# Half of the gate products on GpSimd in a decoder layer's expert stage, with more rows added before it

**Trace summary.** The page is one execution under the profiler, slowest core; times in us unless marked ns, Lnnn a source line. Parts: engine busy times, 40 slices in busy tenths (PEclk is TensorE's granted clock), DMA queues, the critical chain, the costliest instruction groups (busy, mean ns, idle before and its releaser), DMA issues.

```text
span 3491.3 us, 49094 instructions
## 1 busy us (share of the span) xinstructions
PE 3372.7 (97%) x18442; PEld 2834.6 (81%) x18442; DVE 2392.8 (69%) x4314; ACT 1149.0 (33%) x2180; POOL 1656.0 (47%) x1334
## 2 busy tenths in 40 slices
PE   7999999999999999999999996999999999999998
PEld 5666647779988888888899996999997877778886
DVE  2343312431169999848888973778777998999996
ACT  2222211321123333337777751222222222222222
POOL 0000001011134545458777776677765777745541
PEclk9999989999999999999999998999999999999999
DMA  6000023111134444445766786999999999999994
GB/s 232 0 0 0 9 86 139 34 55 37 43 100 142 142 145 145 138 143 174 199 204 190 236 243 216 388 382 385 379 340 355 338 343 331 355 362 367 374 352 156
DMA packets 396630, 720.90 MB, mean 206 GB/s; under 512 B 188192, under 2 KB 206120, under 8 KB 395368
## 3 DMA queue, kind: packets, MB, share of 16 engines
q1 hardware_dynamic: 158696, 411.44, 33.0%
q0 software_dynamic: 90112, 268.76, 20.9%
q10 hardware_dynamic: 147600, 37.75, 4.8%
HBM read 598.47 MB, written 120.34 MB: 206 GB/s over the span
## 4 chain that ended last, share of the span: by engine, by line
PE 74%; DVE 10%; DMA 7%; issue 5%; POOL 4%; ACT 1%; SPq 0%; ACTq 0%; DVEq 0%; POOLq 0%
PE ps L1353 48%; PE ps L476 13%; DVE ps L1835 4%; PE ps L1712 3%; DMA gate_in<-gates 3%; PE ps L1393 2%; POOL own_act L1763 2%; DVE vl L1796 1%; DVE act_in L1790 1%; DMA rows_a<-v_w,where 1%; PE ps L1369 1%; POOL rows_a L1777 1%; PE ps L470 1%; DMA xres<-x 1%; POOL rows_c L1777 1%
## 5 line engine op out<-in xcount | busy, mean ns | idle before, releaser
L1353 PE MATMUL ps<-xdh,uh 128*128 128x288 f32 x2304 | 681.9, 296 | 44.0 <-issue 43.4
L1353 PE MATMUL ps<-xdh,ul 128*128 128x288 f32 x2304 | 681.5, 296 | 0.0
L1353 PE MATMUL ps<-xdl,uh 128*128 128x288 f32 x2304 | 681.4, 296 | 0.0
L1763 POOL DMA_INDIRECT own_act<-hidden_of_own_tokens,where x512 | 563.0, 1100 | 166.8 <-issue 150.7
L1353 PEld LDWEIGHTS ps<-xdh,uh 128*128 128x128 f32 x2304 | 435.2, 189 | 45.6 <-issue 44.2
L1353 PE MATMUL ps<-xoh,uh 128*128 128x512 f32 x1152 | 452.8, 393 | 5.1 <-issue 4.8
L1353 PE MATMUL ps<-xol,uh 128*128 128x512 f32 x1152 | 449.1, 390 | 0.0
L1353 PE MATMUL ps<-xoh,ul 128*128 128x512 f32 x1152 | 448.4, 389 | 0.0
L1503 POOL TENSOR_TENSOR ul<-ur,uh 128x1024 fp32r<-128x1024 f32 x102 | 265.1, 2599 | 368.6 <-ACT uh L1411 368.6
L1353 PEld LDWEIGHTS ps<-xdl,uh 128*128 128x128 f32 x2304 | 435.3, 189 | 0.6
L1353 PEld LDWEIGHTS ps<-xdh,ul 128*128 128x128 f32 x2304 | 435.0, 189 | 0.0
(11 more groups left out here) (280 smaller groups left out, 6204.8 us busy)
## 6 DMA issues: line engine op xcount, KB each, us to landing
ur<-u_t SPq DMA_DIRECT2D x171, 512.0 KB, 4.4
vr<-v_w SPq DMA_DIRECT2D x128, 512.0 KB, 5.8
u_third<-u_t SPq DMA_DIRECT2D x85, 512.0 KB
gates<-gs ACTq DMA_DIRECT2D x9, 4096.0 KB, 29.2
hidden_after_gelu<-hid_f SPq DMA_DIRECT2D x128, 288.0 KB, 5.4
act_in<-hidden_after_gelu SPq DMA_DIRECT2D x128, 288.0 KB, 6.5
gate_in<-gates SPq DMA_DIRECT2D x128, 288.0 KB, 7.6
hidden_of_own_tokens<-hid_o SPq DMA_DIRECT2D x128, 256.0 KB, 2.2
```

What stands on the lines that cost most here:

```text
L1353: i = nc.tensor.matmul(ps[:, h_bank(g, k), 0:w], lhsT, rhs, start=(m == 0), stop=(m == len(parts) - 1))
L1763: e.indirect_dma_start(own_act[:, t, c:c + 1], None, hid_own, bass.IndirectOffsetOnAxis(ap=where[:, t, 1, c:c + 1], axis=0), element_offse ...
```

**Starting point.**

| what | value |
|---|---|
| median of three runs | 3487.41 us |
| profiled execution, its own time | 3494.12 us |
| its span | 3491.3 us |
| TensorE (PE) busy | 3372.7 us, 97% |
| VectorE (DVE) busy | 2392.8 us, 69% |
| GpSimd (POOL) busy | 1656.0 us, 47% |
| ScalarE (ACT) busy | 1149.0 us, 33% |
| 512 activation gathers (L1763) | 563.0 us |
| mean granted TensorE clock | 0.982 |

**Reference program.**

```python
eidx = jnp.take_along_axis(cidx, pos, axis=-1)
gate = jax.nn.softmax(sc, axis=-1)
act = jax.nn.gelu(jnp.einsum('thkd,td->thk', e_u[eidx], xt).astype(jnp.float32))
w = (gate * act).astype(xt.dtype)
return jnp.einsum('thk,thkd->td', w, e_v[eidx])
...
y_prompt = rms_norm(hp, norm_final_g)
```

**Patch.** Three things change. In the last blocks of the dense stage, 13 rows are added per 4 blocks instead of 12, so 17 row additions and gathers move ahead of the output stage; activation gathers are no longer caught up in one go but at most two per row. In the output stage the product of activations and gates of the odd blocks from 5 on (62 of 128) is made on GpSimd, in its stream of gathers, two rows ahead of the place where VectorE comes to the block. The final stores go through four buffers instead of two.

```diff
-    return early + late * 3
+    return early + late * 13 // 4
...
+POOL_BLOCKS = [b for b in range(QUAD + 1, PK, 2)]
+EXPERT_AT = (0, 2, 4, 7)
+def rows_before(b):
+    qd, j = b // QUAD - 1, b % QUAD
+    return max(ROWS1, rows_due_out(qd, EXPERT_AT[j] - 1))
...
-        for i in range(acts, LEAD):
-            act_fetched(e, i)
-        acts = LEAD
-        for i in range(rows):
-            for k in range(acts, ACTS_BY[i]):
+        left = list(POOL_BLOCKS)
+        for i in range(rows, PICKY * HK):
+            while left and rows_before(left[0]) + 2 <= i:
+                pool_gated(e, left.pop(0))
+            row_fetched(e, i)
+            for k in range(acts, min(acts + 2, ACTS_BY[i])):
                 act_fetched(e, k)
-            acts = max(acts, ACTS_BY[i])
-        for i in range(rows, PICKY * HK):
-            row_fetched(e, i)
-            for k in range(acts, ACTS_BY[i]):
-                act_fetched(e, k)
-            acts = max(acts, ACTS_BY[i])
+                acts += 1
+        for b in left:
+            pool_gated(e, b)
...
-        e.wait_ge(sem("gated"), b + 1)
+        need_gated(e, b)
         nc.scalar.activation(wboth(par, j)[:, 0:TD], act_in[:, b % 2, :], ACT.Copy).then_inc(sem("w_hi"), 1)
...
+    def pool_gated(e, b):
+        e.wait_ge(sem(f"act_in_{b % 2}"), (b // 2 + 1) * 16)
+        e.wait_ge(sem(f"gate_in_{b % 2}"), (b // 2 + 1) * 16)
+        nc.gpsimd.tensor_tensor(act_in[:, b % 2, :], act_in[:, b % 2, :], gate_in[:, b % 2, :], ALU.mult).then_inc(again("pool_gated"), 1)
+    def need_gated(e, b):
+        if b in POOL_BLOCKS:
+            need_again(e, "pool_gated", POOL_BLOCKS.index(b) + 1)
+        else:
+            e.wait_ge(sem("gated"), b + 1 - sum(1 for j in POOL_BLOCKS if j < b))
...
     def expert(e, b):
-        expert_gated(e, b)
+        if b not in POOL_BLOCKS:
+            expert_gated(e, b)
         expert_low(e, b)
...
+    def yo_of(i):
+        return (yo_more if i % 4 >= 2 else yo)[:, i % 2, :]
...
-        if i >= 2:
-            e.wait_ge(sem(f"y_out_{i % 2}"), i // 2 * 16)
+        if i >= 4:
+            need_again(e, f"y_out_{i % 4}", i // 4 * 16)
...
                 if b >= 2:
-                    sp.wait_ge(sem("gated"), b - 1)
+                    need_gated(sp, b - 2)
                 load(gate_in[:, b % 2, :], gates_d[b], f"gate_in_{b % 2}")
```

More of the change, by code:

```diff
@@ L300, in hymba_step_kernel @@
     vr = sb("vr", [128, 2, D])
+    at_act_in = cursor[0]
     act_in = sb("act_in", [128, 2, TD])
@@ L353, in hymba_step_kernel @@
     yo = sb("yo", [128, 2, D])
+    cursor[0] = at_vh0
+    yo_more = sb("yo_more", [128, 2, D])
+    cursor[0] = at_act_in
     ysq = sb("ysq", [128, 2, D])
@@ L378, in hymba_step_kernel @@
         "keys_in": ("s_k_in", 32), "final_gain_in": ("w_out_in", 32), "own_acc_in": ("x_in_0", 16),
-        "acc_in_0": ("m_w_in", 32), "acc_in_1": ("s_in", 32), "mem_out": ("w_in_1", 16), "x3_out": ("tokens_ws_in", 64),
+        "acc_in_0": ("m_w_in", 32), "pool_gated": ("own_places", PICKY),
+        "y_out_0": ("v_in_0", PK // 2 * 16), "y_out_1": ("v_in_1", PK // 2 * 16),
+        "y_out_2": ("gate_in_0", PK // 2 * 16), "y_out_3": ("gate_in_1", PK // 2 * 16), "acc_in_1": ("s_in", 32), "mem_out": ("w_in_1", 16), "x3_out": ("tokens_ws_in", 64),
     }
@@ L1842, in scaled_out @@
         e.wait_ge(sem("y_rstd"), i + 1)
-        if i >= 2:
-            e.wait_ge(sem(f"y_out_{i % 2}"), i // 2 * 16)
-        nc.vector.scalar_tensor_tensor(yo[0:p, i % 2, :], whole(t)[0:p, :], rst[0:p, i % 2:i % 2 + 1], fgain[0:p, :],
+        if i >= 4:
+            need_again(e, f"y_out_{i % 4}", i // 4 * 16)
+        if i == 2:
+            e.wait_ge(sem("output"), (NQUAD - 1) * OGRP)
+        nc.vector.scalar_tensor_tensor(yo_of(i)[0:p, :], whole(t)[0:p, :], rst[0:p, i % 2:i % 2 + 1], fgain[0:p, :],
                                        op0=ALU.mult, op1=ALU.mult).then_inc(sem("y_scaled"), 1)
@@ L1855, in o_dve @@
             for k in range(OGRP):
-                if k in (0, 2, 4, 7):
-                    expert(e, (qd + 1) * QUAD + (0, 2, 4, 7).index(k))
+                if k in EXPERT_AT:
+                    expert(e, (qd + 1) * QUAD + EXPERT_AT.index(k))
                 if k in EACH:
@@ L2111, in _ @@
                 sp.wait_ge(sem("y_scaled"), i + 1)
-                load(y[t * 128:t * 128 + width(t), :], yo[0:width(t), i % 2, :], f"y_out_{i % 2}")
-            sp.wait_ge(sem("y_out_0"), (NT // 2 + 1) * 16)
-            sp.wait_ge(sem("y_out_1"), NT // 2 * 16)
+                load(y[t * 128:t * 128 + width(t), :], yo_of(i)[0:width(t), :], f"y_out_{i % 4}")
+            for k in range(4):
+                need_again(sp, f"y_out_{k}", len(Y_ORDER[k::4]) * 16)
             for name in SEEN:
```

**Forecast.** The prediction took GpSimd, full with gathers early in the output stage, as the bound. Net +9 us for products less gathers, +10 in the dense stage, +9 later and -3 at the end gave +25 us: 3512 us, range 3462 to 3560.

**Effect.** Slower: a run takes 0.82% more time than it did.

The changed kernel takes 3517.9 us (median of 10 runs) against 3487.2 us before in the same session: 1.0082 of the time, 95% interval [1.0068, 1.0095]. It is slower by 30.7 us.

A forecast was written before the change was run, and what follows sets the result against it.

The forecast's parts named there:

- Step 1: Output stage between 2900 and 3000: GpSimd, which issues the gathers, has no time left, 99.9 of 100 us with gaps.
- little of the 47 us taken off VectorE comes back: Output stage: VectorE sets no end where GpSimd does, so little of its 47 us relief shortens the time.
- Step 2: Full part of the output stage: about 28 products add 49 us to GpSimd, gathers leaving take off 40, net about +9.
- Step 3: Dense stage: the moved gathers raise GpSimd's work by a twelfth, past the room it has, about +10 us.
- Step 4: Later output stage: each product waits in order for its gate load and holds back row gathers behind it, about +9 us.
- Step 5: End of the kernel: two more output buffers save about 3 us.
- The other side: Slow part: VectorE, 92% busy, really ends the waits; its 47 us relief gives 3460 us; chance of faster 0.35.

**Why the prediction of slower was right, and where its terms were off.**

**The main cause, shown.** For most of the first 400 us of the output stage GpSimd has no free time, and its gathers are what VectorE, and through it TensorE, waits for. 62 products there and later cost 45 us: without them, and with all the rest of the change, the kernel took 3476.3 us (0.9938 of before), with them 3517.9 us (1.0082). It is the time on GpSimd that costs: with idle products in the same places, waiting for no load, and VectorE still making all the real ones, the kernel took 3515.8 us; with fills of about the same length, which read nothing and leave VectorE's instructions as they were, 3509.1 us. And it costs mainly where GpSimd is full: with the last 34 products alone, in the part where the gathers of activations are done, it took 3481.6 us.

What this looks like in 300 us of that part, and 300 us of the later one:

| kernel | matmuls 2700 to 3000 | GpSimd there: gathers + products | rows added by VectorE there (its wait for rows) | matmuls 3100 to 3400 |
|---|---|---|---|---|
| before | 1243 | 206 | 103 (15 us) | 1314 |
| the change | 1190 | 195 + 21 | 93 (28 us) | 1296 |
| the change with the 17 rows put back | 1181 | 201 + 21 | 97 (20 us) | 1288 |
| without products on GpSimd | 1318 | 206 | 103 (5 us) | 1325 |
| GpSimd only waits for the gates | 1281 | 210 | 100 (19 us) | 1325 |
| idle products, no waits | 1201 | 194 + 21 | 94 (24 us) | 1314 |
| fills, no waits | 1206 | 192 + 21 sets of four | 93 (35 us) | 1318 |
| last 34 products alone | 1302 | 207 | 101 (5 us) | 1299 |

GpSimd gets through 206 to 222 of these in the full stretch, a set of fills counted as one; where the change put in 21 products, 11 gathers stayed out. What a missing gather costs shows in the rows that VectorE adds. The program ties rows to quads of 112 matmuls: 279 rows over 30 quads before, 262 after, so 12.0 matmuls a row before and 12.8 after. The 93 rows of the change make 1193 matmuls by that, and 1190 were counted; the 103 rows without products make 1321, and 1318 were counted. TensorE and the rows go in step, and where VectorE waits longer for rows, TensorE falls back.

**Step 1, that GpSimd is full in that part: right.** It was read from busy time plus a gap of 0.30 us behind every gather, 99.9 of 100 us. After the change the same window of 300 us has 243.3 us busy and 56.8 us idle, and only about 6 us of that idle time ended by anything but issue. A busy share of 80% was a full engine. So was the forecast that little of the 47 us taken off VectorE comes back: its busy time fell from 279 to 262 us in that window while TensorE did 53 matmuls less.

**Step 2, the price of the products, 49 us of GpSimd's time in the full part, less 40 us of gathers that leave it, a net of +9 us: right in kind, both terms too large.** One product took 1.50 us on average, against 1.46 us forecast; it has less gap beside it than a gather (0.16 us instead of 0.30 in the stretch below), so 28 of them took about 46 us of GpSimd. By the output stage's length the work alone cost 34.0 us (859.8 with idle products against 825.8 us without products). The other term, 40 us taken off GpSimd by the moved gathers, was oversized more: without products the output stage went from 846.8 only to 825.8 us, 21 us shorter. There TensorE is without a pause (1318 matmuls in 300 us, 1325 in the later stretch), so there is no more to win. 34 less 21 is 13 us, against 9: the net is near because both terms were too large.

**Step 3, +10 us in the dense stage, since 17 more rows pass the room that GpSimd has there: the size was near, the make-up was not foreseen.** The output stage began 11.5 us later. Two things are in it. Before, GpSimd caught up on its activations in one go: 38 gathers from 2079.8 to 2127.4 us and no row among them. VectorE waited 41.95 us for a row, and TensorE then stood still for 34 us. The end of that stretch in the timeline of the kernel before (start, duration; idle before):

```profile
2125.16 0.95 POOL L1763 DMA_INDIRECT own_act<-hidden_of_own_tokens,where  x1 [0.30 <-issue]
2126.41 0.95 POOL L1763 DMA_INDIRECT own_act<-hidden_of_own_tokens,where  x1 [0.30 <-issue]
2127.66 0.95 POOL L1777 DMA_INDIRECT rows_a<-v_w,where  x1 [0.30 <-issue]
...
2132.11 1.29 DVE L1835 SCALAR_TENSOR_TENSOR ps<-rows_a,own_act,ps 128x1024 f32<-128x1024 f32 x1 [41.95 <-DMA rows_a<-v_w,where]
```

TensorE's waits between 2080 and 2240, before and after (total us, times, longest):

```profile
PE ps L1353 <- issue: 36.7, 2, 34.2
```
```profile
PE ps L1369 <- issue: 26.8, 9, 5.1
```

At most two per row, as the change has it, makes the pause shorter and cuts it up, and seems to gain: with the 17 rows put back the output stage began at 2618.7 us, 10.2 us before that of the old kernel. The 17 rows then cost more than that: with them, it began between 2623.5 and 2640.4 us in six profiles of kernels that have the same dense stage, 2634.6 us on average, 16 us after the one with the rows put back. On that average the stage grew by 5.7 us, so that 11.5 us came close to the 10 us forecast is in part luck. That GpSimd sets the pace there fits but is not shown: between 2400 and 2500 it got through 76 gathers in the changed kernel and TensorE made 713 matmuls, and in the kernel with idle products, whose dense stage is the same, 79 and 757. The old kernel and the one with the rows put back have one profile each, so the parts are known to some 8 us. With the products on GpSimd, moving the rows changed nothing in all (3518.4 us with the rows put back, 3517.9 us with them moved).

**Step 4, +9 us later by products that wait in order for their gate loads and hold row gathers back: size and place held, and a loss in the full part was not foreseen.** With only the last 34 products on GpSimd the output stage took 834.3 us, 8.5 us more than without any, and TensorE made 1299 matmuls instead of 1325 between 3100 and 3400, about 6 us at 0.226 us each. GpSimd waited 134.7 us for gates in the 320 us from 3080 on, and 128.6 us in the change itself. First the last 34 products alone, then the change:

```profile
L1809 POOL TENSOR_TENSOR act_in<-act_in,gate_in 128x576 f32<-128x576 f32 x25 | 39.6, 1584 | 134.7 <-DMA gate_in<-gates 134.7
```
```profile
L1809 POOL TENSOR_TENSOR act_in<-act_in,gate_in 128x576 f32<-128x576 f32 x24 | 36.8, 1535 | 128.6 <-DMA gate_in<-gates 128.6
```

VectorE's idle time before its row additions there was 12 us with the last 34 products and 2 us without any, as the step says. But ScalarE waits for these products as well, and which of the two costs the 6 us stays open. The wait alone does not: with GpSimd only waiting for the gates, TensorE made 1325 matmuls there, as many as without products. What such waits lost lay in the full part: 1281 matmuls instead of 1318, and 8.8 us of the output stage (834.6 against 825.8 us). By medians, waits alone cost 16.5 us and idle work 39.6 us, together more than the 45 us of the real products; in these two kernels VectorE also keeps the products that the change takes from it, so they are no sum.

**Step 5, -3 us at the end by four output buffers: wrong.** The way from the last matmul of the quads to the end took 15.6 us before and 15.4 us after.

**The other side, that VectorE is what ends the waits and its relief would win some 27 us, fell.** TensorE's pauses in the full part do end with VectorE's instructions, but VectorE itself waits there for gathered rows, 28 us in 300 us after the change. With VectorE keeping all products and GpSimd making idle ones, the kernel took 3515.8 us, hardly less than the 3517.9 us of the change, whose products also wait for their gates: of a gain of 27 us from the relief nothing is to be seen.

**The sum, +25 us against 30.7 measured: near in part by luck.** The products were priced at 58 us in all (49 and 9) and cost 45; what leaves the output stage was priced at 40 us and gave 21. The two errors point opposite ways and largely cancel.

**What to carry to other kernels.**

Count an engine's gaps as well as its busy time before giving it work: an engine that issues gathers can be full at 80% busy, and what an idle-looking engine takes over is then paid by the loads that it issues. Move work to it only in the stretch where its own waits show room: 34 products in the half-idle stretch still cost about 7 us, and 28 in the full one, by difference, 38 us. And look at what a relieved engine waits for first; here it was the very engine that took the work.

**What the runs showed of the hardware.**

VectorE's subtraction of two SBUF tiles was held up by a GpSimd product that ran at that moment. In the changed kernel (start, duration):

```profile
2778.31 1.44 POOL L1809 TENSOR_TENSOR act_in<-act_in,gate_in 128x576 f32<-128x576 f32 x1
2778.44 2.40 DVE L1822 TENSOR_TENSOR vl<-vr,vh 128x1024 fp32r<-128x1024 f32 x1
2779.78 0.68 ACT L1754 ACTIVATE w<-act_in 128x576 fp32r<-128x576 f32 x1 [8.13 <-POOL act_in L1809]
2779.91 1.79 POOL L1791 DMA_INDIRECT rows_c<-v_w,where  x1 [0.16 <-issue]
```

The product ends at 2779.75 and the subtraction at 2780.84, 1.09 us later: it took 2.40 us instead of 1.22, nearly as if it had begun when the product ended. Over the 43 between 2700 and 3000 the mean rose to 1.59 us. With fills on GpSimd in the products' places it stayed at 1.218 us. The Trainium skill, page "SBUF — State Buffer", section "SBUF: two separate sides", says that the two engines share one pair of ports as an exclusive lock, which a VectorE operation with two SBUF inputs takes only against a GpSimd operation that reads SBUF; both the delay and the fills agree.

A product of 576 columns took 0.75 us on VectorE and 1.50 us on GpSimd. The Trainium skill, page "GPSIMD Engine Reference", section "4.1 Engine selection", calls GpSimd about twice as slow for operations of two inputs; the trace agrees, 2.0 times.
